# Last latent loop: the sixteen early gate halves start ahead of the first scores, and the second head's weights are split ahead of the loop

## The chip, the cores and the metric

The kernel runs on one core of a Trainium2 chip. The metric is the device time of one execution in microseconds (us); the engines of the core are TensorE (PE, matmuls), VectorE (DVE), ScalarE (ACT), GpSimd (POOL) and SyncE (SP, whose queue issues the loads of the weights). They run side by side, each through its own list in order, and wait for one another on semaphores.

## The reference

Two layers of a diffusion backbone work on 256 context tokens and 256 latent tokens of width 1024. Each layer is half a SwiGLU block, a mixing block, and half a SwiGLU block again. The mixing block, cut to what matters:

```python
px = split_proj(modulate(rms_norm(x, norm_g[l, 1]), mx[3], mx[4]) @ w_in[l])   # q, k, v, latents, fourier, gates
yd_x = diff_out(diff_attend(...))                      # differential attention, 4 heads
ym_x = merge_heads(mla_attend(qn, qr, kn, kr, vm))     # latent attention, 8 heads
yf_x = fourier_mix(px[6])
def merge_branches(pg, yd, ym, yf, w_bd, w_bm, w_bf, w_o):
    g = jax.nn.sigmoid(pg.reshape(pg.shape[:-1] + (N_BRANCHES, D_MODEL)))
    merged = g[..., 0, :] * (yd @ w_bd) + g[..., 1, :] * (ym @ w_bm) + g[..., 2, :] * (yf @ w_bf)
    return merged @ w_o
```

In the last layer only the latent tokens go on, so attention has 256 queries and 512 keys for each head, and the gate projection `pg` (24 tiles of 128 columns) is needed for the latent tokens alone.

## The kernel before

Every product of two matrices is done as three: each operand is split into a high part and a low part, and TensorE adds high times high, high times low and low times high (lines 567 to 569). The weights come in a fixed list of *units*. A unit is loaded by one DMA that SP issues (L487) into one of two buffers `w_raw`, alternating; ScalarE casts each of its two halves to the high part `w_hi` (`round_half`, L1143); VectorE subtracts that from the raw half to get the low part `w_lo` (`split_half`, L1702); then TensorE may use the half. There are two buffers at each of these places too. So the load of unit u is issued once unit u-2 has been split by VectorE, and the cast of a half of unit u also waits until TensorE has used that half of unit u-2.

This change is about the loop of the latent attention (`mla_attention`) in the last layer. It goes over 16 *items*, two query tiles of 128 for each of 8 heads. TensorE's step t of the loop issues, in this order: the scores of item t+2 (L985 to L987, `scores`), the transposes of the probabilities of item t-2 (L867), the outputs of item t-3 (L997, `token_outputs`, called PV below), one half of a *gate unit* (`gate_piece`: 24 matmuls of 256 columns, one of sixteen tiles of the gate projection, done early here), and at every second step the query and key projection of a head (`mla_head`). On ScalarE step t is: the exponential of item t's scores (L1351), the copy of a finished gate half out of PSUM (L1502), the copy of the transposed probabilities (L1508), the high parts of a new head's keys and queries (L1485, L1490), and casts of weights (L1143). On VectorE: the negative maximum of item t's scores (L2064), the reciprocal of a sum (L2205), the scaling of an output (L2212, which frees the one PSUM bank that the outputs use), the rotary embedding of a head's queries (L2109 to L2111), the low parts of its keys and queries (L2182, L2191; the latter releases the scores of that head on TensorE), and splits of weights (L1702).

Which unit is which is told by two tables, numbered from the start of the stage: `A_UK[1]` gives the unit with the weights of each of the eight heads (two halves of 384 and 256 columns), and `A_GATE` those of the eight gate units (two halves of 1024). `gate_at(l, t)` says which gate half (numbered n, 0 to 15) step t of TensorE works on; ScalarE and VectorE ask for `gate_at(l, t - 1)` at their own step t, and cast and split the same half of the unit two further on. `head_at(l, t)` gives the head whose projection step t does; the last layer does head 1 ahead of the loop and heads 2 to 7 at t = 0, 2, ..., 10. `step_at` says at which step ScalarE and VectorE cast and split a unit ahead.

Before the change the gate halves are n = t-1, at steps 1 to 16; the loop goes to step 18. In the words below S0, S1, ... are the scores of item 0, 1, ...; PV0, PV1, ... its outputs; "unit 15" is number 15 of the two tables.

## Time and profile before

| | us |
|---|---|
| median of 3 runs | 2210.54 |
| lowest, highest | 2209.74, 2216.17 |
| the execution that was profiled | 2211.97 |
| its span, first to last instruction | 2209.9 |
| TensorE busy in the span | 2141.5 (97%) |
| VectorE, ScalarE busy | 1390.2, 866.4 |
| mean granted TensorE clock, 1 is full | 0.993 |

The span is the time from the first to the last instruction of the profiled execution; what lies around it is 2.1 us. Busy times are sums of instruction durations with overlaps taken once. A row of the timeline has the start in us from the beginning of the span, the length, the engine and line, the operation with what it writes and reads, how many are merged in the row, and in brackets the idle time of the engine just before with the instruction that ended it.

### The profile page before, as it was taken

The numbers are of one execution on the slowest core, as the hardware profiler recorded it, in microseconds if no ns is written. First come the engines' busy times: TensorE is split into PE (matmuls) and PEld (weight loads), VectorE is DVE, ScalarE is ACT, GpSimd is POOL, SyncE is SP. The second block draws the span as 40 slices with busy tenths as digits, with TensorE's granted clock in tenths as the row PEclk, the third lists the DMA queues.
The fourth block names the chain that finished last, engine by engine and source line by source line (L and its number), as shares of the span: only waits on it lengthen the run. The fifth ranks groups of instructions, "written<-read, shape, count | busy, mean of one in ns | idle before, by whom it ended". The sixth has DMA issues, their size and how long they took to land.

```text
span 2209.9 us, 30348 instructions
## 1 busy us (share of the span) xinstructions
PE 2141.5 (97%) x12124; PEld 1862.9 (84%) x12124; DVE 1390.2 (63%) x2378; ACT 866.4 (39%) x1490; POOL 67.7 (3%) x78
## 2 busy tenths in 40 slices
PE   6999999999999999999999999999999999998998
PEld 3888888987888888888888898888888888998998
DVE  5789986675563334566877556676648565566554
ACT  3321223545463223532222352222236555545444
POOL 0000001000000000100000100000010000000001
PEclk9999999999999999999999999999999999999999
DMA  6545554321212222334544334365423123254453
GB/s 268 202 169 180 209 185 134 138 77 32 60 66 96 100 92 75 115 133 144 185 160 155 122 112 143 124 216 202 150 98 134 65 92 142 83 178 173 174 195 125
DMA packets 75947, 304.07 MB, mean 138 GB/s; under 512 B 7456, under 2 KB 15392, under 8 KB 59168
## 3 DMA queue, kind: packets, MB, share of 16 engines
q1 hardware_dynamic: 56800, 234.79, 30.8%
q10 hardware_dynamic: 19008, 67.35, 8.5%
q8 instruction: 96, 1.57, 0.3%
q14 instruction: 43, 0.35, 0.0%
HBM read 297.92 MB, written 4.19 MB: 137 GB/s over the span
## 4 chain that ended last, share of the span: by engine, by line
PE 67%; DVE 3%; ACT 3%; DMA 1%; issue 1%; DVEq 0%; ACTq 0%
PE ps L567 20%; PE ps L569 20%; PE ps L568 20%; DVE w_lo L1702 2%; PE ps L997 1%; ACT w_hi L1143 1%; PE ps L867 1%; PE ps L1051 1%; PE ps L853 0%; DMA w_raw<-in_merge 0%; PE ps L1041 0%; PE ps L875 0%; PE ps L855 0%; PE ps L856 0%; PE ps L627 0%
## 5 line engine op out<-in xcount | busy, mean ns | idle before, releaser
L567 PE MATMUL ps<-xn_hi,w_hi 128*128 128x512 f32 (+1 forms) x2336 | 821.0, 351 | 24.1 <-DVE xn_lo L1857 7.6
L1143 ACT CAST w_hi<-w_raw 128x1024 fp32r<-128x1024 f32 (+5 forms) x516 | 443.6, 871 | 1002.8 <-PE ps L569 651.1
L1702 DVE TENSOR_TENSOR w_lo<-w_raw,w_hi 128x1024 fp32r<-128x1024 f32 (+5 forms) x516 | 515.9, 1005 | 489.4 <-ACT w_hi L1143 487.3
L569 PE MATMUL ps<-xn_lo,w_hi 128*128 128x512 f32 (+1 forms) x2336 | 810.8, 347 | 0.0
L568 PE MATMUL ps<-xn_hi,w_lo 128*128 128x512 f32 (+1 forms) x2336 | 810.5, 347 | 0.0
L567 PEld LDWEIGHTS ps<-xn_hi,w_hi 128*128 128x128 f32 x2336 | 444.6, 190 | 85.0 <-issue 20.1
L569 PEld LDWEIGHTS ps<-xn_lo,w_hi 128*128 128x128 f32 x2336 | 444.2, 190 | 55.0
L568 PEld LDWEIGHTS ps<-xn_hi,w_lo 128*128 128x128 f32 x2336 | 444.8, 190 | 52.8
L567 PE MATMUL ps<-split_scratch,w_hi 128*128 128x512 f32 (+1 forms) x1036 | 361.7, 349 | 2.0 <-DVE scratch L2322 1.4
L569 PE MATMUL ps<-split_scratch,w_hi 128*128 128x512 f32 (+1 forms) x1036 | 359.0, 347 | 0.0
L568 PE MATMUL ps<-split_scratch,w_lo 128*128 128x512 f32 (+1 forms) x1036 | 359.0, 347 | 0.0
L1748 DVE SCALAR_TENSOR_TENSOR scratch<-ada_w,c_columns,scratch 128x512 f32<-128x512 f32 x392 | 271.3, 745 | 2.8
L567 PEld LDWEIGHTS ps<-split_scratch,w_hi 128*128 128x128 f32 x1036 | 196.3, 189 | 26.2 <-DVE scratch L2322 2.0
L569 PEld LDWEIGHTS ps<-split_scratch,w_hi 128*128 128x128 f32 x1036 | 196.2, 189 | 24.4
L568 PEld LDWEIGHTS ps<-split_scratch,w_lo 128*128 128x128 f32 x1036 | 196.3, 189 | 23.4
L2012 DVE TENSOR_TENSOR scratch<-scratch,ps 128x512 f32<-128x512 f32 (+1 forms) x88 | 54.5, 620 | 132.2 <-PE ps L569 113.9
L1645 POOL TENSOR_TENSOR scratch<-scratch 128x512 f32<-128x512 f32 (+1 forms) x42 | 46.0, 1096 | 1541.3 <-ACT scratch L1290 1514.6
L1936 DVE SCALAR_TENSOR_TENSOR x_res<-ps,gate_half,x_res 128x256 f32<-128x256 f32 x120 | 53.4, 478 | 43.1 <-PE ps L569 42.6
L2064 DVE TENSOR_REDUCE score_negmax<-ps 128x1 f32<-128x512 f32 (+3 forms) x72 | 53.2, 741 | 3.4 <-PE ps L987 1.9
L2016 DVE TENSOR_TENSOR split_scratch<-scratch,split_scratch 128x512 fp32r<-128x512 f32 (+1 forms) x88 | 54.3, 617 | 0.0
L1248 ACT CAST split_scratch<-scratch 128x512 fp32r<-128x512 f32 (+1 forms) x88 | 49.7, 565 | 11.4 <-DVE scratch L2012 11.2
L1351 ACT ACTIVATE scratch<-ps,score_negmax 128x512 f32<-128x512 f32 (+1 forms) x48 | 29.1, 613 | 55.6 <-DVE score_negmax L2064 28.9
(179 smaller groups left out, 1575.8 us busy)
## 6 DMA issues: line engine op xcount, KB each, us to landing
w_raw<-in_up SPq DMA_DIRECT2D x88, 1024.0 KB, 4.8
ada_w<-in_ada ACTq DMA_DIRECT2D x128, 512.0 KB, 4.4
w_raw<-in_dn SPq DMA_DIRECT2D x32, 768.0 KB, 4.7
w_raw<-in_merge SPq DMA_DIRECT2D x32, 768.0 KB, 4.3
w_raw<-in_dn SPq DMA_DIRECT2D x32, 640.0 KB, 4.3
w_raw<-in_proj SPq DMA_DIRECT2D x20, 1024.0 KB, 4.7
w_raw<-in_wout SPq DMA_DIRECT2D x16, 512.0 KB, 3.6
w_raw<-in_gate SPq DMA_DIRECT2D x8, 1024.0 KB, 4.8
```

What stands on the lines that cost most here:

```text
L567: nc.tensor.matmul(out, w_hi, hi, start=first, stop=False)
L568: nc.tensor.matmul(out, w_lo, hi, start=False, stop=False)
L569: return nc.tensor.matmul(out, w_hi, lo, start=False, stop=last)
L1143: nc.scalar.copy(wh[:, u % 2, h, 0:w], raw[:, u % RAW, h, 0:w]).then_inc(hi_ready, 1)
L1248: nc.scalar.copy(hh[:, fl, cols], ht[:, b, cols]).then_inc(hhi_ready, 1)
L1645: nc.gpsimd.tensor_tensor(acc[:, cols], acc[:, cols], sq[:, j % 2, cols], ALU.add).then_inc(acc_ready, 1)
L1702: nc.vector.tensor_tensor(wl[:, u % 2, h, 0:w], raw[:, u % RAW, h, 0:w], wh[:, u % 2, h, 0:w].bitcast(F32), ALU.subtract).then_inc(split_r ...
L1748: ins = nc.vector.scalar_tensor_tensor(out=total, in0=w, scalar=column, in1=total, op0=ALU.mult, op1=ALU.add)
L1936: ins = nc.vector.scalar_tensor_tensor(out=xt, in0=ps[:, 2 * (q % 2), st], scalar=g, in1=xt, op0=ALU.mult, op1=ALU.add)
L2012: nc.vector.tensor_tensor(ht[:, b, cols], sil[:, b, cols], ps[:, 2 * (q % 2) + 1, cols], ALU.mult).then_inc(psum_free, 1)
L2016: nc.vector.tensor_tensor(hl[:, fl, cols], ht[:, b, cols], hh[:, fl, cols].bitcast(F32), ALU.subtract).then_inc(h_ready, 1)
L2064: nc.vector.tensor_reduce(nm[:, a % 4, 0:n], src, axis=AX_X, op=ALU.max, negate=True).then_inc(negmax_ready, 1)
```

## The change

Two tables and the order of work in the last layer's loop change. Gate units and head units trade places, so that the first gate unit comes between head 1's and head 2's weights (unit 15), and each later gate unit stands one place further up until the last two. The first gate half now runs ahead of S0, the second between S1 and the loop, steps 1 to 14 do n = t+1, and steps 15 and 16 do none. ScalarE and VectorE cast and split head 2's unit (now 16) ahead of the loop, and the helper `gate_at` gives them work at their steps -1 and 0: the copy of halves 0 and 1 out of PSUM, and the casts and splits of the two halves of unit 17 (now the second gate unit).

```diff
--- before.py
+++ after.py
@@ -63,8 +63,8 @@
 
 ROPES = [("q", 0), ("k", 0), ("q", 1), ("k", 1), ("q", 2), ("q", 3), ("k", 2), ("k", 3)]
 A_Q23, A_K23, A_V, A_L, A_F, A_KVV = 2, 3, 4, 6, 9, 12
-A_UK = [[11, *range(14, 21)], [11, 14, 15, 17, 19, 21, 23, 25]]
-A_GATE = [16, 18, 20, 22, 24, 26, 27, 28]
+A_UK = [[11, *range(14, 21)], [11, 14, 16, 18, 20, 22, 24, 26]]
+A_GATE = [15, 17, 19, 21, 23, 25, 27, 28]
 EARLY = 2 * len(A_GATE)
 EVACS = ["q01.0", "q01.1", "k01.0", "k01.1", "q23.0", "q23.1", "k23.0", "k23.1", "v0.0", "v0.1", "v1.0", "v1.1",
          "L0.0", "L0.1", "L1.0", "L1.1", "L2.0", "F0.0", "F0.1", "F1.0", "F1.1", "kvv0.0", "kvv0.1", "kvv1.0", "kvv1.1"]
@@ -117,10 +117,10 @@
             add(kind, n, w, 0)
         for h in range(1, MLA_HEADS):
             add("uk", 1, (QC * P, KVC * P), 0)
-            if l == DEPTH - 1 and h >= 2:
+            if l == DEPTH - 1:
                 add("gate", 1, (1024, 1024), 0)
         early = EARLY if l == DEPTH - 1 else 0
-        add("gate", early // 2 and 2, (1024, 1024), 0)
+        add("gate", 1 if early else 0, (1024, 1024), 0)
         mark(("merge", l))
         add("br", early // 2, (512, 512))
         add("merge", DC * NB - early, (1024, 512))
@@ -450,8 +450,8 @@
 
         def gate_at(l, t):
 
-            n = t - 1
-            return (att(l, A_GATE[n // 2]), n % 2, n) if l == DEPTH - 1 and 0 <= n < EARLY else None
+            n = t + 2 if t < 0 else t + 1
+            return (att(l, A_GATE[n // 2]), n % 2, n) if l == DEPTH - 1 and t and 0 <= n < EARLY else None
 
         def merge_pieces(l):
 
@@ -999,8 +999,12 @@
                                                start=(kc == 0), stop=(kc == nk // P - 1))
                     ins.then_inc(pv_done, 1)
 
+                if gate_at(l, -2) is not None:
+                    gate_piece(*gate_at(l, -2))
                 scores(0)
                 scores(1)
+                if gate_at(l, -1) is not None:
+                    gate_piece(*gate_at(l, -1))
                 for t in range(len(items) + 3):
                     if t + 2 < len(items):
                         scores(t + 2)
@@ -1476,7 +1480,7 @@
                 round_unit(att(l, A_UK[l][1]))
                 take_values(l, "kvv1.0")
                 take_values(l, "kvv1.1")
-                round_unit(att(l, A_UK[l][2]))
+                round_unit(att(l, A_UK[l][1] + 1))
 
             def head_keys(l, h):
                 if h >= 2:
@@ -1493,6 +1497,8 @@
             def mla_attention(l):
                 items, pairs = item_list(l, MLA_HEADS)
                 a0, g0 = done["item"], done["pair"]
+                if l == DEPTH - 1:
+                    round_unit(att(l, A_UK[l][2]))
                 for t in range(-1, len(items) + 2):
                     if 0 <= t < len(items):
                         scores_exp(a0 + t, (B_S + t % 3,), [Pm[:, t % 3]], items[t][4], a0 + t - 2 if t >= 3 else 0)
@@ -1514,7 +1520,7 @@
                     if gate_at(l, t - 1) is not None:
                         u, h, _ = gate_at(l, t - 1)
                         round_half(u + 2, h)
-                    if step_at(l, t, "round") is not None:
+                    if step_at(l, t, "round") is not None and (l < DEPTH - 1 or step_at(l, t, "round") > 1):
                         round_unit(att(l, A_UK[l][step_at(l, t, "round")]) + 2)
                 done["item"] += len(items)
                 done["pair"] += len(items)
@@ -2168,7 +2174,7 @@
                 head_keys(l, 0)
                 head_queries(l, 0)
                 split_unit(att(l, A_UK[l][1]))
-                split_unit(att(l, A_UK[l][2]))
+                split_unit(att(l, A_UK[l][1] + 1))
 
             def mla_rope(l, h):
 
@@ -2196,6 +2202,8 @@
                 items, pairs = item_list(l, MLA_HEADS)
                 a0, g0 = done["item"], done["pair"]
                 inverted = []
+                if l == DEPTH - 1:
+                    split_unit(att(l, A_UK[l][2]))
                 for t in range(-1, len(items) + 4):
                     if 0 <= t < len(items):
                         negmax(a0 + t, (B_S + t % 3,), items[t][4])
@@ -2221,7 +2229,7 @@
                     if gate_at(l, t - 1) is not None:
                         u, h, _ = gate_at(l, t - 1)
                         split_half(u + 2, h)
-                    if step_at(l, t, "split") is not None:
+                    if step_at(l, t, "split") is not None and (l < DEPTH - 1 or step_at(l, t, "split") > 1):
                         split_unit(att(l, A_UK[l][step_at(l, t, "split")]) + 2)
                 done["item"] += len(items)
                 done["pair"] += len(items)
```

VectorE, around the loop's start, before. The rows begin with the splits of units 14 and 15, ahead of the loop, and go to the negative maximum of item 1; the last L1702 row is unit 16 (`w_lo` low parts, `score_negmax` the maxima, `rope_tmp` and `ps` the rotary embedding, `split_scratch` the low parts of a head's keys and queries).

```order
L1702 TENSOR_TENSOR w_lo<-w_raw,w_hi 128x384
L1702 TENSOR_TENSOR w_lo<-w_raw,w_hi 128x256
L1702 TENSOR_TENSOR w_lo<-w_raw,w_hi 128x384
L1702 TENSOR_TENSOR w_lo<-w_raw,w_hi 128x256
L2064 TENSOR_REDUCE score_negmax<-ps 128x1
L2109 TENSOR_TENSOR rope_tmp<-ps,rope_m 32x256
L2110 TENSOR_TENSOR ps<-ps,rope_m 32x256
L2111 TENSOR_TENSOR ps<-ps,rope_tmp 32x256
L2182 TENSOR_TENSOR split_scratch<-ps,split_scratch 64x512
L2191 SCALAR_TENSOR_TENSOR split_scratch<-ps,split_scratch 96x256
L1702 TENSOR_TENSOR w_lo<-w_raw,w_hi 128x1024 x2
L2064 TENSOR_REDUCE score_negmax<-ps 128x1
```

The same place after the change, from the split of unit 15 on:

```order
L1708 TENSOR_TENSOR w_lo<-w_raw,w_hi 128x1024 x2
L1708 TENSOR_TENSOR w_lo<-w_raw,w_hi 128x384
L1708 TENSOR_TENSOR w_lo<-w_raw,w_hi 128x256
L1708 TENSOR_TENSOR w_lo<-w_raw,w_hi 128x1024
L2070 TENSOR_REDUCE score_negmax<-ps 128x1
L2115 TENSOR_TENSOR rope_tmp<-ps,rope_m 32x256
L2116 TENSOR_TENSOR ps<-ps,rope_m 32x256
L2117 TENSOR_TENSOR ps<-ps,rope_tmp 32x256
L2188 TENSOR_TENSOR split_scratch<-ps,split_scratch 64x512
L2197 SCALAR_TENSOR_TENSOR split_scratch<-ps,split_scratch 96x256
L1708 TENSOR_TENSOR w_lo<-w_raw,w_hi 128x1024
L2070 TENSOR_REDUCE score_negmax<-ps 128x1
```

Between the splits ahead of the loop and the first negative maximum there is now a split of 1024 columns, that of unit 17's first half; the other half comes behind head 1's queries.

ScalarE at the same place, before: from the casts of unit 15 to the exponential of item 1.

```order
L1143 CAST w_hi<-w_raw 128x384
L1143 CAST w_hi<-w_raw 128x256
L1351 ACTIVATE x_res,prob_sum<-ps,score_negmax 128x512
L1485 CAST split_scratch<-ps 64x512
L1490 ACTIVATE split_scratch<-ps 96x256
L1143 CAST w_hi<-w_raw 128x1024 x2
L1351 ACTIVATE x_res,prob_sum<-ps,score_negmax 128x512
```

After, from the casts of unit 15 to the exponential of item 1:

```order
L1147 CAST w_hi<-w_raw 128x1024 x2
L1147 CAST w_hi<-w_raw 128x384
L1147 CAST w_hi<-w_raw 128x256
L1508 COPY ada_w<-ps 128x256
L1147 CAST w_hi<-w_raw 128x1024
L1355 ACTIVATE x_res,prob_sum<-ps,score_negmax 128x512
L1508 COPY ada_w<-ps 128x256
L1489 CAST split_scratch<-ps 64x512
L1494 ACTIVATE split_scratch<-ps 96x256
L1147 CAST w_hi<-w_raw 128x1024
L1355 ACTIVATE x_res,prob_sum<-ps,score_negmax 128x512
```

The copy of gate half 0 and the cast of unit 17's first half now come ahead of the first exponential (L1355 here), and the copy of gate half 1 ahead of head 1's keys (L1489).

VectorE at the loop's end, before: from the split of the last step but four to the last two outputs.

```order
L1702 TENSOR_TENSOR w_lo<-w_raw,w_hi 128x512
L2064 TENSOR_REDUCE score_negmax<-ps 128x1
L2205 RECIPROCAL prob_rsum<-prob_sum 128x1
L2212 TENSOR_SCALAR x_res<-ps,prob_rsum 128x64
L1702 TENSOR_TENSOR w_lo<-w_raw,w_hi 128x512
L2205 RECIPROCAL prob_rsum<-prob_sum 128x1
L2212 TENSOR_SCALAR x_res<-ps,prob_rsum 128x64
L1702 TENSOR_TENSOR w_lo<-w_raw,w_hi 128x512
L2212 TENSOR_SCALAR x_res<-ps,prob_rsum 128x64
L1702 TENSOR_TENSOR w_lo<-w_raw,w_hi 128x512
L2212 TENSOR_SCALAR x_res<-ps,prob_rsum 128x64 x2
```

After, from the same negative maximum on to the last outputs:

```order
L1708 TENSOR_TENSOR w_lo<-w_raw,w_hi 128x512
L2070 TENSOR_REDUCE score_negmax<-ps 128x1
L2213 RECIPROCAL prob_rsum<-prob_sum 128x1
L2220 TENSOR_SCALAR x_res<-ps,prob_rsum 128x64
L1708 TENSOR_TENSOR w_lo<-w_raw,w_hi 128x512
L2213 RECIPROCAL prob_rsum<-prob_sum 128x1
L2220 TENSOR_SCALAR x_res<-ps,prob_rsum 128x64 x4
```

The last split of the loop now stands ahead of the last four scalings (L2220), where before one split stood ahead of each of the scalings but the last.

## Rows read from the trace of the kernel before

**Rows 1.** Page, busy time of the engines.

```profile
PE 2141.5 (97%) x12124; PEld 1862.9 (84%) x12124; DVE 1390.2 (63%) x2378; ACT 866.4 (39%) x1490; POOL 67.7 (3%) x78
```

**Rows 2.** Timeline of PE at the start of the last layer's loop.

```profile
1798.44 0.40 PE L985 MATMUL ps<-split_scratch 96*128 96x512 f32 x1
...
1799.14 0.40 PE L985 MATMUL ps<-split_scratch 96*128 96x512 f32 x1
...
1802.53 0.50 PE L985 MATMUL ps<-split_scratch 96*128 96x512 f32 x1 [2.54 <-DVE split_scratch L2191]
...
1810.82 0.39 PE L567 MATMUL ps<-xn_hi,w_hi 128*128 128x256 f32 x1 [0.16 <-ACT ada_w L1502]
```

**Rows 3.** Timeline of ACT at the same place and two heads on.

```profile
1796.66 0.82 ACT L1143 CAST w_hi<-w_raw 128x384 fp32r<-128x384 f32 x2
...
1800.74 0.56 ACT L1485 CAST split_scratch<-ps 64x512 fp32r<-64x512 f32 x1
...
1810.40 0.36 ACT L1502 COPY ada_w<-ps 128x256 f32<-128x256 f32 x1
...
1825.89 1.05 ACT L1143 CAST w_hi<-w_raw 128x1024 fp32r<-128x1024 f32 x1 [1.80 <-DMA w_raw<-in_gate]
```

**Rows 4.** Timeline of DVE at the same place and two heads on.

```profile
1799.34 0.69 DVE L2064 TENSOR_REDUCE score_negmax<-ps 128x1 f32<-128x512 f32 x1 [1.24 <-PE ps L987]
...
1802.81 2.36 DVE L1702 TENSOR_TENSOR w_lo<-w_raw,w_hi 128x1024 fp32r<-128x1024 f32 x2 [0.34 <-ACT w_hi L1143]
...
1826.97 1.23 DVE L1702 TENSOR_TENSOR w_lo<-w_raw,w_hi 128x1024 fp32r<-128x1024 f32 x1 [4.19 <-ACT w_hi L1143]
```

**Rows 5.** Timeline of SP's queue: loads of weights.

```profile
1787.38 2.74 SPq L487 DMA_DIRECT2D w_raw<-in_uk  x2
1794.80 0.34 SPq L487 DMA_DIRECT2D w_raw<-in_gate  x1
...
1821.15 0.33 SPq L487 DMA_DIRECT2D w_raw<-in_gate  x1
```

**Rows 6.** The tile in_gate: loads of gate units, issue to landing.

```profile
DMA to landing us min/median/max: 4.7/4.8/6.5
```

**Rows 7.** Timeline of PE over the loop's last five steps.

```profile
1890.84 0.60 PE L867 MATMUL ps<-ident,x_res 128*128 128x128 f32 x4
1891.28 1.00 PE L997 MATMUL ps<-scratch 128*128 128x64 f32 x8
...
1895.05 0.60 PE L867 MATMUL ps<-ident,x_res 128*128 128x128 f32 x4
...
1902.06 1.08 PE L997 MATMUL ps<-scratch 128*128 128x64 f32 x8 [1.36 <-DVE x_res L2212]
1902.97 1.05 PE L1025 MATMUL ps<-ident,x_res 128*128 128x128 f32 x8
```

**Rows 8.** Timeline of DVE over the same steps.

```profile
1893.30 0.27 DVE L2212 TENSOR_SCALAR x_res<-ps,prob_rsum 128x64 f32<-128x64 f32 x1
...
1901.63 0.28 DVE L2212 TENSOR_SCALAR x_res<-ps,prob_rsum 128x64 f32<-128x64 f32 x1
1903.24 0.28 DVE L2212 TENSOR_SCALAR x_res<-ps,prob_rsum 128x64 f32<-128x64 f32 x1 [1.33 <-PE ps L997]
```

**Rows 9.** Timeline of PE behind three of its waits.

```profile
1876.33 1.75 PE L997 MATMUL ps<-scratch 128*128 128x64 f32 x8 [1.93 <-DVE x_res L2212]
...
1881.73 0.40 PE L985 MATMUL ps<-split_scratch 96*128 96x512 f32 x1
...
2002.85 1.02 PE L639 MATMUL ps<-mean_weights_x,scratch 128*128 128x4 f32 x4 [4.32 <-POOL scratch L1645]
```

**Rows 10.** Windows: start:end, length, PE busy, granted clock, DMA share, GB/s.

```profile
1800.00:1804.00 4.00, 1.47 (x9) 1.00 0.42 159
1876.00:1880.00 4.00, 3.67 (x18) 0.57 0.64 252
2004.00:2008.00 4.00, 2.24 (x8) 0.50 0.90 317
```

## The prediction, made before the changed kernel had run

> **What bounds the kernel now.** I read the page's busy times first: TensorE works 97% of the span [rows 1], so a stretch can only be worth what TensorE stands idle in it, and moving its work about changes the time by the idle time that goes or comes. Next I read TensorE's timeline over the last layer's loop, from the first scores at 1798.44 to the transposes behind the last output at 1902.97, and looked only at the rows with a bracket. There is one wait of 2.54 us ahead of S2 and one of 0.16 ahead of the second gate half [rows 2], one of 1.93 at step 12 and one of 1.36 ahead of the last output [rows 7, 9]. In between, PV waits a little at every second step. All these waits end with VectorE or ScalarE, not with a load. Then I followed those two engines and SP's queue at the places where the order changes. The reader should see in them who stands ahead of whom, since each engine works its list strictly in order.
>
> Durations that I use: one item's scores 0.70 us (1798.44 to 1799.14) [rows 2]; transposes 0.44 (1890.84 to 1891.28), one PV 0.91 (1902.06 to 1902.97), and a step of transposes, PV and a gate half 4.21 (1890.84 to 1895.05), so a gate half is 4.21 - 0.44 - 0.91 = 2.86 us [rows 7].
>
> **The start of the loop.** What the change wants to fill is the wait ahead of S2. Before, head 1's projection ends at 1798.44, S0 and S1 follow, and S2 starts at 1802.53, 3.19 us after VectorE begins the first negative maximum at 1799.34 [rows 2, 4]: rotary embedding, keys and queries of head 1 lie in between. Now step by step:
> - Unit 15 is now a gate unit. Its load is the second of the row at 1787.38, out by 1790.1 [rows 5]; the longest landing of such a load is 6.5 us [rows 6], so it is there by 1796.6, when ScalarE comes to it at 1796.66 [rows 3]. Of 1024 columns, VectorE starts the split 1.08 us after ScalarE starts the cast (1825.89 to 1826.97) and needs 1.23 for one and 2.36 for two [rows 3, 4]. The first half is thus ready at 1796.66 + 1.08 + 1.23 = 1798.97, and with 0.15 from VectorE to TensorE (1901.63 + 0.28 to 1902.06) [rows 7, 8] gate half 0 starts at 1799.12, 0.68 late. It ends at 1801.98, S0 and S1 at 1803.38, gate half 1 at 1806.24.
> - The second half is split at 1797.74 + 2.36 = 1800.10. Only then may SP issue the load of unit 17 (same buffer). Before, a gate load issued at 1821.15 let its cast start at 1825.89, 4.74 later [rows 3, 5], so this cast starts near 1804.86. The last load ahead of it, of unit 16, still goes out at 1794.80, with two table loads behind it, and they are long through.
> - ScalarE and VectorE now have the cast and the split of unit 17's first half **ahead** of item 0's exponential and negative maximum. VectorE starts that split at 1804.86 + 1.08 = 1805.94, and the maximum at 1805.94 + 1.18 = 1807.12. S2 comes 3.19 later, 1810.31, and a little later still since the copy of gate half 1 (0.36 [rows 3]) now stands ahead of head 1's keys; the rotary embedding runs beside it, so between 0 and 0.36, and I take 0.2: S2 at 1810.5.
> - Before, S2 plus the two gate halves that now come ahead of it would be 1802.53 + 5.72 = 1808.25. **The start loses 2.26 us**: the wait ahead of S2 is not filled, it grows from 2.54 to 1810.51 - 1806.24 = 4.27, and is now put down to a load. The unknown is the landing, 4.7 to 6.5 [rows 6]: 0 to 1.8 more.
>
> Splitting head 2's weights ahead of the loop (0.8 us on ScalarE, as for the unit cast at 1796.66 [rows 3], and about as much on VectorE) costs nothing: both would otherwise stand waiting for unit 17's load. It gives nothing either, since head 2's projection did not wait before. Without that cover it would cost those 0.8.
>
> **The middle.** The wait of 0.16 for the copy of a gate half goes, since the previous gate half is now copied long before. At steps 3 to 11 the kinds and sizes of the casts, splits and loads are the same as before at the same step, with other unit numbers; three splits of 1024 columns still stand together at step 11, so the 1.93 us [rows 9] stay. At steps 12 and 13 the splits are of 512 columns instead of 1024, and the loads of the units behind go out earlier; nobody waits for either there, so they count nothing. If this cover is wrong, the cost is a wait as at step 12, up to 1.5 once.
>
> **The end.** Steps 15 and 16 lose their gate halves. Let T be the end of the last one (before: of the one before the last two, 1890.84). The output bank is single, so a PV waits for the scaling of the previous one: from PV start to PV start 1903.24 - 1902.06 + 0.28 + 0.15 = 1.61 us [rows 7, 8]. After the change PV12 is at T + 0.44; its scaling stands behind the last split, as it did before at 1893.30 with 0.27 [rows 8], T + 2.73; so PV13 at T + 2.88, its end at 3.79, the last transposes to 4.23, PV14 at 4.49, PV15 at 6.10, done at T + 7.01. Before, it was 1902.97 - 1890.84 = 12.13 with two gate halves in it, 6.41 without. **The end loses 0.60 us.** The 1.36 us wait goes, since its split is gone, but three shorter ones take its place. Were no split in the way, PV13 would start at T + 2.05 and the end would gain 0.2; that bounds it from below.
>
> **The clock.** At 1876.33, behind 1.93 us of idling, the granted clock was 0.57 in the mean of four us [rows 10], in part 1.2 and in part 2.4 GHz; PV and a gate half took 1881.73 - 1876.33 = 5.40 instead of 0.91 + 2.86 = 3.77 [rows 7, 9], which costs 1.6 us. Behind the 2.54 us ahead of S2 it stayed at 1.00; behind 4.32 us at 2002.85 it was 0.50 throughout [rows 9, 10]. A wait of 4.27 is nearest to that last one, so I take a fall there, priced at the 1.6 of the other (bounds 0 and 1.6, since a fall within the wait is partly hidden).
> The Trainium skill, page "TensorE: Matmul & The Clock Gate", Part 1, says that the clock knows only two rates and that an idle stretch drops it to half until work has gone on for a while. By that rule the new wait costs beyond its own length, and the sum is 4.3; if the two waits are taken at their length alone, it is 2.7.
>
> **Sum.** 2.26 - 0.16 + 0.60 + 1.6 = 4.3 us slower. The profiled execution's own time was 2211.97, span 2209.9; after the change that one would be about 2216.3. The median of the runs is 1.4 lower than the profiled one, 2210.54, so the forecast for it is **2214.8 us**. That is 0.19%, and about 0.3% (6.6 us) is what a measurement of this kernel can tell from no change.
>
> **The rivals.**
> - *The clock does not fall.* For it: it stayed full behind 2.54 us [rows 10]. Sum 2.7, time 2213.2; if the fall at step 12 is missed as well because the phases move, 2211.6.
> - *The load is not on the path.* For it: before, no wait of TensorE in this loop ended with a load. Then S2 waits for gate half 1's own end at 1806.24, its copy (0.36 and some 0.2 to pass on), and the 1.79 from head 1's keys to S2 (1800.74 to 1802.53 [rows 2, 3]): 1808.6, still 0.3 behind. Total 0.3 - 0.16 + 0.6 = 0.8, time 2211.3. Against it: the cast's place ahead of the exponential, in the order shown with the change.
> - *The gap is filled as laid out and the end costs nothing.* At most 2.7 us of idling and the 1.6 of the fall at step 12 go: 2206 to 2208. Against it: both chains above. Even this is within 0.3%.
> - *Slower beyond 0.3%: unit 17's load lands late.* Its place is ScalarE's cast ahead of the first exponential; every us of landing beyond 4.74 is one us at the end. At 6.5, the longest gate load [rows 6], the time is 2216.5; from 4.74 + 6.6 - 4.3 = 7.1 on it is beyond 0.3%, 2217.2 and more. For it: such a landing did occur, and nothing hides this one. Against it: their median is 4.8.
>
> **Chances.** Forecast 0.46; clock does not fall 0.22; load not on the path 0.12; gap filled 0.08; late load 0.12. Leaving out the gap filled and the far part of the late load puts the range at 2209.5 to 2218.5. Slower beyond 0.3% comes from the late load and from a fall at both places with it: 0.11. Faster by that much needs more idling to go than the loop has at its start: 0.03. The rest, 0.86, is no change that can be told.
>
> **What the profile after would show.** Right: a wait of about 0.7 ahead of gate half 0; one near 4.3 ahead of S2; ScalarE's cast of unit 17's first half ended by a load of in_gate at about 1804.9; the wait at step 12 still 1.9; three waits of 0.3 to 1.1 in the last steps and the last output's wait short; the last layer's loop ends 2.7 later, or 4.3 with a granted clock below 1 near 1810. Wrong: S2 by 1808.6, which would mean that the load does not rule; or new waits at steps 3 to 14, which would mean that the middle is not the same.

## The result, and the profile after

In 18 runs of each on the same chips the changed kernel took 2215.38 us in the median (2213.37 to 2220.74) and the kernel before 2212.59 (2208.76 to 2216.43). The ratio is 1.0013, with a 95% interval of 1.0007 to 1.0019: slower by 2.9 us, between 1.5 and 4.2, which lies inside the 0.3% named as what a measurement can tell from no change. In these runs the median before is 2 us above that of the three runs that the prediction had; so forecasts are compared here as differences. The execution that was profiled after the change took 2213.37 us, the fastest of its 18; the one before took 2211.97.

TensorE's busy time is what it was [rows 1]:

```profile
PE 2142.1 (97%) x12124; PEld 1863.8 (84%) x12124; DVE 1389.9 (63%) x2378; ACT 867.1 (39%) x1490; POOL 67.4 (3%) x78
```

The timeline of TensorE after the change, over the same loop (start, length, engine, line, what it does, and in brackets the idle time before it). Line numbers of TensorE's loop are those of before up to the inserted calls; the transposes behind the last output are L1029.

```profile
1797.40 0.36 PE L567 MATMUL ps<-xn_hi,w_hi 128*128 128x256 f32 x1 [0.51 <-DVE w_lo L1708]
...
1808.79 0.50 PE L985 MATMUL ps<-split_scratch 96*128 96x512 f32 x1 [4.03 <-DVE split_scratch L2197]
...
1830.31 1.08 PE L997 MATMUL ps<-scratch 128*128 128x64 f32 x8 [0.47 <-DVE x_res L2220]
...
1883.72 1.15 PE L997 MATMUL ps<-scratch 128*128 128x64 f32 x8 [1.94 <-DVE x_res L2220]
...
1889.07 0.40 PE L985 MATMUL ps<-split_scratch 96*128 96x512 f32 x1
...
1898.19 0.60 PE L867 MATMUL ps<-ident,x_res 128*128 128x128 f32 x4
...
1901.05 1.08 PE L997 MATMUL ps<-scratch 128*128 128x64 f32 x8 [0.87 <-DVE x_res L2220]
...
1904.29 1.08 PE L997 MATMUL ps<-scratch 128*128 128x64 f32 x8 [0.54 <-DVE x_res L2220]
...
1905.20 1.05 PE L1029 MATMUL ps<-ident,x_res 128*128 128x128 f32 x8
```

Against [rows 2] and [rows 7]: gate half 0 waits 0.51 us for its weights; S2 waits 4.03 instead of 2.54; the wait at every second step is still 0.47 and that at step 12 still 1.94, with slow work behind it (1883.72 to 1889.07 for a PV and a gate half, 5.35 us, against 5.40 before [rows 9]); from the transposes of step 15 to those behind the last output it is 1905.20 - 1898.19 = 7.01 us, with waits of 0.87 and 0.54 in it.

What S2 waits for is told by three other timelines, ScalarE's first, then VectorE's, then SP's queue:

```profile
1800.53 0.37 ACT L1508 COPY ada_w<-ps 128x256 f32<-128x256 f32 x1 [2.88 <-PE ps L569]
...
1803.24 1.05 ACT L1147 CAST w_hi<-w_raw 128x1024 fp32r<-128x1024 f32 x1 [2.34 <-DMA w_raw<-in_gate]
...
1806.18 0.69 ACT L1355 ACTIVATE x_res<-ps,score_negmax 128x512 f32<-128x512 f32 x1 [1.89 <-DVE score_negmax L2070]
...
1806.86 0.36 ACT L1508 COPY ada_w<-ps 128x256 f32<-128x256 f32 x1
```

```profile
1804.32 1.22 DVE L1708 TENSOR_TENSOR w_lo<-w_raw,w_hi 128x1024 fp32r<-128x1024 f32 x1 [5.13 <-ACT w_hi L1147]
...
1805.46 0.68 DVE L2070 TENSOR_REDUCE score_negmax<-ps 128x1 f32<-128x512 f32 x1
```

```profile
1798.41 0.33 SPq L487 DMA_DIRECT2D w_raw<-in_gate  x1
```

ScalarE copies gate half 0 at 1800.53 and then waits 2.34 us for the load that SP issued at 1798.41; the cast starts 4.83 later, VectorE's split at 1804.32 after 5.13 us of idling, the first negative maximum at 1805.46, and S2 3.33 us behind that (3.19 before, so the copy of gate half 1 ahead of head 1's keys adds 0.14).

The granted clock in three windows (start and end, length, TensorE's busy time and count, then the clock, 1 being full; last the DMA share and GB/s):

```profile
1808.00:1812.00 4.00, 3.21 (x13) 0.69 0.20 35
1884.00:1888.00 4.00, 4.00 (x24) 0.57 0.35 131
1900.00:1904.00 4.00, 2.77 (x22) 1.00 0.38 131
```

It falls right behind the 4.03 us and again at step 12, as it did there before [rows 10]. In the last steps it is full.

To compare kernels I use one stretch, since TensorE's work ahead of it and behind it is the same in all of them: from the second tile of the kv weights to the transposes behind the last output. Its start in TensorE's timeline, before and after:

```profile
1793.01 0.38 PE L853 MATMUL ps<-w_hi,split_scratch 128*128 128x256 f32 x1 [0.59 <-ACT scratch L1381]
```

```profile
1791.29 0.38 PE L853 MATMUL ps<-w_hi,split_scratch 128*128 128x256 f32 x1 [0.59 <-ACT scratch L1385]
```

It takes 109.96 us before (1793.01 to 1902.97) and 113.91 after (1791.29 to 1905.20): 3.95 us more in the profiled executions. Their whole spans differ by less, 2211.6 - 2209.9 = 1.7 us, since the same work outside the stretch took 2099.9 us in the one and 2097.7 in the other. Over the twelve profiles it took 2097.7 to 2101.9 (span less stretch). So one execution's whole time can't show an effect of this size; the stretch can, and the medians tell what it comes to.

Each ratio below comes from runs beside runs of the kernel before in the same set; the waits, the stretch and the clock come from one profiled execution of each kernel.

| kernel | stretch | wait at S2 | wait at step 12 | clock fell behind | ratio to before, interval |
|---|---|---|---|---|---|
| before | 109.96 | 2.54 | 1.93 | step 12 | |
| after | 113.91 | 4.03 | 1.94 | S2, step 12 | 1.0013, 1.0007 to 1.0019 |
| e1 cast behind | 110.56 | 1.98 | 1.94 | step 12 | 0.9999, 0.9990 to 1.0009 |
| e2 copy behind too | 108.35 | none | 1.94 | nowhere | 0.9991, 0.9982 to 1.0001 |
| e3 half load | 110.86 | 2.48 | 1.94 | step 12 | one run |
| e4 tail | 113.01 | 3.99 | 1.94 | S2, step 12 | 1.0008, 0.9999 to 1.0017 |
| e5 spread | 111.05 | 3.89 | none | S2 | 1.0009, 0.9999 to 1.0019 |
| e6 filled | 110.83 | 0.80 | 1.94 | nowhere | 1.0002, 0.9993 to 1.0012 |
| e7 all three mended | 106.47 | none | none | nowhere | 0.9977, 0.9968 to 0.9986 |
| e8 before, spread | 107.93 | 2.54 | none | S2 | 0.9979, 0.9970 to 0.9988 |
| e9 e7 with an earlier copy | 105.71 | none | none | nowhere | 0.9972, 0.9961 to 0.9983 |
| e10 after again | 113.74 | 3.86 | 1.94 | S2, step 12 | 1.0009, 1.0000 to 1.0018 |

### The profile page after: what moved, and what is told of

The parts are those of the page before. It is cut to its first block, busy times and chain, and to the rows that moved or that the text cites. A ratio compares the mean times of both kernels' runs of the same rounds, so it can differ in the third digit from the quotient of the medians.

```text
span 2211.6 us, 30348 instructions
## 1 busy us (share of the span) xinstructions
PE 2142.1 (97%) x12124; PEld 1863.8 (84%) x12124; DVE 1389.9 (63%) x2378; ACT 867.1 (39%) x1490; POOL 67.4 (3%) x78
## 4 chain that ended last, share of the span: by engine, by line
PE 68%; DVE 3%; ACT 3%; DMA 1%; issue 1%; DVEq 0%; ACTq 0%
PE ps L567 20%; PE ps L568 20%; PE ps L569 20%; DVE w_lo L1708 2%; PE ps L997 1%; ACT w_hi L1147 1%; PE ps L867 1%; PE ps L1055 1%; PE ps L853 0%; PE ps L1045 0%; PE ps L875 0%; PE ps L856 0%; PE ps L855 0%; PE ps L627 0%; PE ps L985 0%
## 5 line engine op out<-in xcount | busy, mean ns | idle before, releaser
L1355 ACT ACTIVATE scratch<-ps,score_negmax 128x512 f32<-128x512 f32 (+1 forms) x48 | 29.2, 613 | 55.6 <-DVE score_negmax L2070 28.9
```

## The experiments

**The start: what holds S2.** Three kernels, each made from the changed one. e1 takes the load out of the way of the first negative maximum:

```diff
 # ScalarE's loop; VectorE's the same with split_half
-                    if gate_at(l, t - 1) is not None:
+                    if gate_at(l, t - 1) is not None and t >= 0:
                         u, h, _ = gate_at(l, t - 1)
+                        if t == 0:
+                            round_half(u + 2, 0)
                         round_half(u + 2, h)
```

> The changed kernel, but ScalarE casts and VectorE splits the first half of unit 17 behind head 1's keys and queries (step 0) instead of at step -1, ahead of item 0's exponential and negative maximum. Theory (the wait ahead of S2 is the load of unit 17, standing in order ahead of the first negative maximum): the load leaves the path, VectorE's first maximum starts 1.2 us after S0 does, and S2 waits only for the copy of gate half 1 and what follows it, 1.93 us from that copy's start to S2 plus 0.2, so the wait falls from 4.03 to about 2.1 us and the loop, from the end of head 1's projection to the transposes behind the last output, from 108.5 to about 106.6, or 105.3 if the clock stays full as well. Rival (the wait is head 1's own chain of rotary embedding, keys and queries, whatever stands ahead of it): the wait stays at 4.0.

TensorE's timeline of e1, ahead of S2:

```profile
1807.80 0.50 PE L985 MATMUL ps<-split_scratch 96*128 96x512 f32 x1 [1.98 <-DVE split_scratch L2199]
```

1.98 us instead of 4.03, and the clock stayed full there. What is left is the copy of gate half 1 that stands ahead of head 1's keys. e2 moves that too:

```diff
-                    if gate_at(l, t - 1) is not None:
+                    if gate_at(l, t - 1) is not None and t != 0:
                         u, h, n = gate_at(l, t - 1)
                         used(u, h)
                         nc.scalar.copy(early_gates[:, n, :], ps[:, B_GATE, LAT]).then_inc(gate_taken, 1)
...
                         head_queries(l, step_at(l, t, "queries"))
+                    if gate_at(l, t - 1) is not None and t == 0:
+                        u, h, n = gate_at(l, t - 1)
+                        used(u, h)
+                        nc.scalar.copy(early_gates[:, n, :], ps[:, B_GATE, LAT]).then_inc(gate_taken, 1)
```

> As e1, and the copy of gate half 1 out of PSUM also stands behind head 1's keys and queries on ScalarE. Theory (two things stand in order ahead of head 1's chain: the load, and the copy that waits for gate half 1): the chain of 3.19 us from the first maximum now runs wholly beside gate half 1, and the wait ahead of S2 is 0 to 0.2 us; the clock stays at 2.4 GHz there; the loop takes 108.5 - 4.0 - 1.3 = 103.2 us, 1.3 less than before the change, and the time is 2211 us or 0.06% below before. Rival (the copy costs only its own 0.36 us): 0.3 below e1, wait 1.8.

TensorE's timeline of e2, the first waits behind gate half 0:

```profile
1813.76 0.50 PE L985 MATMUL ps<-split_scratch 96*128 96x512 f32 x1 [0.22 <-DVE split_scratch L2203]
...
1816.23 0.39 PE L567 MATMUL ps<-xn_hi,w_hi 128*128 128x256 f32 x1 [1.07 <-ACT ada_w L1508]
```

VectorE's timeline of e2, the two splits of step 0, item 1's maximum and item 2's:

```profile
1808.23 2.36 DVE L1714 TENSOR_TENSOR w_lo<-w_raw,w_hi 128x1024 fp32r<-128x1024 f32 x2 [1.78 <-ACT w_hi L1147]
1810.50 0.69 DVE L2076 TENSOR_REDUCE score_negmax<-ps 128x1 f32<-128x512 f32 x1
...
1814.43 0.68 DVE L2076 TENSOR_REDUCE score_negmax<-ps 128x1 f32<-128x512 f32 x1
```

There is no wait ahead of S2 any more, so the theory of the two things in order holds. But two casts and splits of 1024 columns at step 0 make item 1's and item 2's maxima late, and 1.29 us come back, 0.22 at S4 (1813.76) and 1.07 at gate half 3 behind it. The stretch is 108.35, near the 113.91 - 4.0 - 1.3 = 108.6 that the theory gives with the clock fall at S2 gone and the one at step 12 kept. That is luck: the 1.29 came back, and the fall at step 12, worth some 1.5 us (see the clock below), stayed away too, though its wait is there. With that fall e2's stretch would be about that of the kernel before. e3 keeps the order of the changed kernel and leaves out the second half of unit 17's load, so that gate half 3 is computed from other weights:

```diff
+                    if u == att(DEPTH - 1, A_GATE[1]):
+                        dst, src = dst[:, 0:1], src[:, 0:1]
                     sp.dma_start(dst, src).then_inc(raw_loaded[slot], 16)
```

> The changed kernel, but the load of unit 17 brings only its first half, 512 KB instead of 1024 (gate half 3 is computed from other weights). Theory (landing of this load is on the path, us for us): loads of 512 KB land in 3.6 us instead of 4.8, so the wait ahead of S2 falls from 4.03 to about 2.9 us, with all else as in the changed kernel. Rival (ScalarE's and VectorE's own work ahead of the first maximum is the cause, not the landing): the wait stays at 4.0.

Timelines of SP's queue, ScalarE and TensorE in e3:

```profile
1799.15 0.33 SPq L489 DMA_DIRECT2D w_raw<-in_gate  x1
```

```profile
1802.43 1.05 ACT L1149 CAST w_hi<-w_raw 128x1024 fp32r<-128x1024 f32 x1 [0.79 <-DMA w_raw<-in_gate]
```

```profile
1807.98 0.50 PE L987 MATMUL ps<-split_scratch 96*128 96x512 f32 x1 [2.48 <-DVE split_scratch L2199]
```

From issue to cast it is 3.28 us instead of 4.83, 1.55 less, and the wait ahead of S2 falls by 4.03 - 2.48 = 1.55 too: each microsecond of the landing is one of the wait. The gain is larger than the 1.2 expected, since this load landed in 3.3 us and not in 3.6.

**The clock.** e6 gives TensorE work in the wait, with a result that nobody reads:

```diff
+                if l == DEPTH - 1:
+                    for _ in range(14):
+                        nc.tensor.matmul(ps[:, 5, :], xnh[:, 0, LAT.start:LAT.start + P], xnh[:, 0, :], start=True, stop=True)
                 for t in range(len(items) + 3):
```

> The changed kernel with 14 more matmuls of 512 columns, whose result nobody reads, between the second gate half and S2, some 3.2 us of TensorE inside its wait of 4.03. Theory (the granted clock falls at S2 because TensorE stood idle ahead of it): the wait shrinks to about 0.8 us of idling, S2 starts when it did (12.05 us behind the end of head 1's projection), the granted clock stays at 1.00 from S2 on, and S2 to the first output of step 12 takes 73.6 us instead of 74.9, so that the kernel is about 1.3 us faster than with the change alone. Rival (the fall comes whatever TensorE does, or costs nothing): no difference.

TensorE's timeline of e6, and its granted clock in two windows:

```profile
1810.66 0.50 PE L985 MATMUL ps<-split_scratch 96*128 96x512 f32 x1 [0.80 <-DVE split_scratch L2200]
...
1884.05 1.07 PE L997 MATMUL ps<-scratch 128*128 128x64 f32 x8 [1.94 <-DVE x_res L2223]
```

```profile
1809.00:1813.00 4.00, 3.20 (x18) 1.00 0.00 0
1884.00:1888.00 4.00, 3.95 (x33) 1.00 0.38 132
```

The idling shrinks to 0.80 and the clock stays full. From S2 to the PV of step 12 it takes 1884.05 - 1810.66 = 73.39 us, against 1883.72 - 1808.79 = 74.93 after the change: the fall behind S2 costs 1.54 us. The fall at step 12 stayed away as well, with the same wait of 1.94 in front: from that PV to the end it is 19.97 us against 21.48, so that fall costs 1.51. The rival is refuted for the first place. Over all ten runs of e6 the mean granted clock was 0.9931, against 0.9917 in the 29 runs of the changed kernel (with e10), which bears it out; the ratio alone, 1.0002 with 0.9993 to 1.0012, does not part e6 from the changed kernel. Why the second fall went isn't shown: e2 lost it without the added matmuls, while e1 and e3, which also had no fall at S2, kept it.

**The end.** e4 moves one split of VectorE behind the scaling of an output:

```diff
                                                 rr[:, (a0 + t - 4) % 8, 0:1], None, ALU.mult).then_inc(o_ready, 1)
+                    if gate_at(l, t - 2) is not None and gate_at(l, t - 2)[2] == EARLY - 1:
+                        split_half(gate_at(l, t - 2)[0] + 2, 1)
...
-                        u, h, _ = gate_at(l, t - 1)
-                        split_half(u + 2, h)
+                        u, h, n = gate_at(l, t - 1)
+                        if n < EARLY - 1:
+                            split_half(u + 2, h)
```

> The changed kernel, but VectorE splits the last half of the loop (second half of unit 30) behind the scaling of the output at step 16 instead of ahead of it. Theory (in the last steps the scaling of PV12 stands behind that split, and the rest is the chain of single outputs, 1.61 us from PV start to PV start): the wait of 0.87 ahead of PV13 falls to 0.1 or less with 0.3 to 0.5 left ahead of the others, and from the transposes of step 15 to those behind the last output it is 6.2 us instead of 7.01. Rival (the end is bound by the copies of the transposed probabilities on ScalarE): 7.0 as before.

TensorE's timeline of e4 over the last steps:

```profile
1900.16 0.60 PE L867 MATMUL ps<-ident,x_res 128*128 128x128 f32 x4
...
1902.14 1.08 PE L997 MATMUL ps<-scratch 128*128 128x64 f32 x8
...
1903.76 1.07 PE L997 MATMUL ps<-scratch 128*128 128x64 f32 x8
...
1905.38 1.08 PE L997 MATMUL ps<-scratch 128*128 128x64 f32 x8 [0.54 <-DVE x_res L2220]
...
1906.29 1.05 PE L1029 MATMUL ps<-ident,x_res 128*128 128x128 f32 x8
```

The wait of 0.87 is gone, the last three PVs start 1.62 apart, and from step 15's transposes it is 6.13 us, 0.88 less. That is within the noise of the runs' ratio and only the trace shows it.

**Step 12.** e5 spreads the last casts and splits of the loop over steps 11 to 15, on ScalarE (shown) and VectorE alike:

```diff
+        SPREAD = {11: [(27, 1)], 12: [(28, 0)], 13: [(28, 1), (29, 0)], 14: [(29, 1), (30, 0)], 15: [(30, 1)]}
...
+                    if l == DEPTH - 1 and t in SPREAD:
+                        for u, h in SPREAD[t]:
+                            round_half(att(l, u), h)
+                        continue
```

> The changed kernel, but the casts and splits of the last gate unit (28) leave step 11, where three of 1024 columns stand together, for steps 12 and 13, and those of units 29 and 30 follow at steps 13 to 15. Theory (the wait of 1.94 at step 12 is the third and second of these splits, 2.3 us on VectorE ahead of the scaling that frees the output bank): the wait at step 12 goes, a new one of about 0.5 comes at step 14, and the granted clock stays at 2.4 GHz through the end of the loop; the loop is 1.4 us shorter by the waits, and 2.9 where the changed kernel had the clock fall at step 12. The wait of 4.03 ahead of S2 stays. Rival (the wait at step 12 comes from the load of unit 28): it stays near 1.9.

TensorE's timeline of e5, its first two waits behind step 10:

```profile
1891.61 1.08 PE L999 MATMUL ps<-scratch 128*128 128x64 f32 x8 [0.23 <-DVE x_res L2226]
...
1897.25 0.63 PE L869 MATMUL ps<-ident,x_res 128*128 128x128 f32 x4 [0.23 <-ACT scratch L1516]
```

The 1.94 is gone whole, and 0.23 comes back at step 14 and 0.23 ahead of step 16's transposes, so the splits of step 11 are what the wait at step 12 came from. The stretch is 2.86 us shorter than after the change, some 1.4 by the waits and the rest, about the 1.5 of a fall, by the clock. The runs do not bear this gain out: the ratio, 1.0009 with 0.9999 to 1.0019, does not tell e5 from the changed kernel, and the profiled execution was the fastest of its ten, 2211.07 against a median of 2215.41. The mean granted clock of the ten was 0.9910, lower than the changed kernel's 0.9917; where it fell in the others isn't recorded.

**Versions that beat both.** e7 joins the edits of e2, e4 and e5 on the changed kernel, with one half of unit 17 at step 0 and the other at step 1 (only this part is shown, ScalarE's; VectorE's is the same with split_half):

```diff
-                        round_half(u + 2, h)
+                        round_half(u + 2, 0 if t == 0 else h)
+                    if l == DEPTH - 1 and t == 1:
+                        round_half(att(l, 17), 1)
```

> The changed kernel with its start mended as in e2 (cast and split of unit 17 and the copy of gate half 1 behind head 1's keys and queries), but with only one half of unit 17 at step 0 and the other at step 1, the end mended as in e4 and the last unit's splits spread as in e5. Theory (the waits are separate and each goes with its cause): no wait of TensorE over 0.6 us from the end of head 1's projection on, none at S4 or at the next gate half, and the clock at 1.00 throughout the loop. From the start of the kv weights' second tile to the transposes behind the last output e2 took 108.4 us; this one takes 1.3 less at steps 1 and 2, 1.4 less at step 12 and 0.8 less at the end, 104.9, against 110.0 before the change: some 5 us faster than before, 0.2%. Rival (waits that go come back elsewhere, since VectorE is the bound of the loop): 107 to 108.

Timelines of TensorE and ScalarE in e7:

```profile
1814.89 0.39 PE L569 MATMUL ps<-xn_hi,w_hi 128*128 128x256 f32 x1 [1.98 <-ACT ada_w L1510]
```

```profile
1813.80 0.69 ACT L1357 ACTIVATE x_res<-ps,score_negmax 128x512 f32<-128x512 f32 x1 [1.98 <-DVE score_negmax L2082]
...
1814.48 0.36 ACT L1510 COPY ada_w<-ps 128x256 f32<-128x256 f32 x1
```

The stretch is 106.47 us, between theory and rival. The new wait of 1.98 ahead of gate half 3 is the copy of gate half 2 (L1510), which stands behind item 2's exponential, whose maximum is late because of the splits at step 1. e9 puts the copy first at that step (against e7):

```diff
+                    if gate_at(l, t - 1) is not None and t == 2:
+                        u, h, n = gate_at(l, t - 1)
+                        used(u, h)
+                        nc.scalar.copy(early_gates[:, n, :], ps[:, B_GATE, LAT]).then_inc(gate_taken, 1)
                     if 0 <= t < len(items):
                         scores_exp(a0 + t, (B_S + t % 3,), [Pm[:, t % 3]], items[t][4], a0 + t - 2 if t >= 3 else 0)
-                    if gate_at(l, t - 1) is not None and t != 0:
+                    if gate_at(l, t - 1) is not None and t not in (0, 2):
```

> As e7, but the copy of gate half 2 stands ahead of item 2's exponential at ScalarE's step 2. Theory (e7's new wait of 1.98 us ahead of gate half 3 is this copy, standing behind an exponential whose negative maximum is late, though gate half 2 was long done): the wait goes or is below 0.2, and the stretch from the start of the kv weights' second tile to the transposes behind the last output falls from 106.5 to about 104.5 us, against 110.0 before the change; ratio to before about 0.997. Rival (VectorE is the bound there, so the wait moves to S5 or the next output): 106 and more.

TensorE's timeline of e9:

```profile
1822.26 0.39 PE L569 MATMUL ps<-xn_hi,w_hi 128*128 128x256 f32 x1 [0.94 <-ACT ada_w L1514]
...
1827.43 1.08 PE L999 MATMUL ps<-scratch 128*128 128x64 f32 x8 [0.90 <-DVE x_res L2236]
```

The 1.98 went, but 0.94 came at a later gate half and the next PV waits 0.90 instead of 0.47. The stretch is 105.71, a gain of 0.76 over e7. The theory held for the place and not for what follows it: item 2's maximum is still late behind the splits of step 1. The ratio, 0.9972, is the lowest here, though its interval overlaps e7's and e8's.

e8 leaves the change out and only spreads the casts and splits of the kernel before (ScalarE's part; VectorE's is the same with its splits):

```diff
+        SPREAD = {11: [(26, 1)], 12: [(27, 0)], 13: [(27, 1)], 14: [(28, 0)], 15: [(28, 1), (29, 0)], 16: [(29, 1)]}
...
+                    if l == DEPTH - 1 and t > 10:
+                        for u, h in SPREAD.get(t, ()):
+                            round_half(att(l, u), h)
+                        continue
...
+                if l == DEPTH - 1:
+                    round_unit(att(l, 30))
```

> The kernel before, with the tables unchanged, but the casts and splits of its last gate units spread over steps 11 to 16, and those of unit 30 behind the loop. Theory (the 1.93 us at step 12 and the 1.36 ahead of the last output come from splits ahead of the scaling of an output): both fall below 0.5, the clock stays full at step 12, and the loop is 1.93 + 1.36 - 0.8 + 1.5 = 4.0 us shorter than before; the wait of 2.54 ahead of S2 stays. Rival (it is the gate halves at steps 15 and 16 that hold the end up): 1.36 stays.

TensorE's timeline of e8, and its clock behind S2:

```profile
1803.62 0.79 PE L987 MATMUL ps<-split_scratch 96*128 96x512 f32 x1 [2.54 <-DVE split_scratch L2199]
...
1813.15 0.40 PE L987 MATMUL ps<-split_scratch 96*128 96x512 f32 x1
...
1901.11 1.08 PE L999 MATMUL ps<-scratch 128*128 128x64 f32 x8 [0.54 <-DVE x_res L2220]
```

```profile
1803.00:1807.00 4.00, 3.38 (x13) 0.50 0.00 0
```

The waits of 1.93 and 1.36 are gone but for 0.54 ahead of the last output. In this execution the clock fell behind the 2.54 us ahead of S2, as it had not in the profile before [rows 10]: S2 to S4 takes 1813.15 - 1803.62 = 9.53 us. The row of S4 in the kernel before's timeline of TensorE is

```profile
1809.35 0.40 PE L985 MATMUL ps<-split_scratch 96*128 96x512 f32 x1
```

so from S2, at 1802.53 [rows 2], it took 6.82 there with the same work in between, 2.71 less. Even so the stretch is 107.93, and this execution was the slowest of e8's eleven, 2211.64 against a median of 2207.90. The ratio, 0.9979, cannot be told from e7's or e9's. Most of what they gain over before (0.21% of 0.28% by the ratios) is therefore to be had without the change.

**The changed kernel again**, in the last set:

> The changed kernel once more, beside the others on the same chip. Theory: the waits repeat to 0.1 us (0.51, about 4.0, 0.47 five times less one, 1.94, 0.87, 0.54), since they come from the order and from durations; what differs from one execution to another is where the granted clock falls, worth 1.5 us each. Ratio to before 1.001 to 1.002.

TensorE's timeline, ahead of S2:

```profile
1809.23 0.50 PE L985 MATMUL ps<-split_scratch 96*128 96x512 f32 x1 [3.86 <-DVE split_scratch L2197]
```

All waits repeat to 0.2 us and the stretch to 0.2; the clock fell at the same two places.

## Why the prediction was right

- **Sign and place.** The change was forecast to make the wait that it fills longer, and it did. S2's wait was forecast at 4.27 and is 4.03; counted from the start of the stretch, S2 comes 7.98 us later (9.52 before, 17.50 after); less two gate halves of 2.86 that is 2.26, the number of the prediction. The unknown in it, the landing, came out close to the 4.74 that was taken (4.83 from issue to cast), and not at the 6.5 that was possible. e1 and e3 show the cause, ScalarE and VectorE waiting in order for unit 17's load ahead of the first maximum, and e2 shows the rest of the wait to be the copy of gate half 1.
- **Gate half 0** was forecast 0.68 late behind the projection; it waits 0.51, and that is 0.67 from where it could have started, since a wait is counted from the modelled end of a matmul, 0.16 behind the next one's start.
- **Head 2's weights ahead of the loop** cost nothing, as said: VectorE idles 5.13 us behind them for the load. That they give nothing wasn't tried alone.
- **The middle** was forecast unchanged: 0.47 and 1.94 repeat. The wait of 0.16 for a gate half's copy went, as said, but this term was sized too small. From S4 to S5, with the same work in between, it took 6.90 us before (1809.35, shown with e8, to 1816.25) and 6.48 after. TensorE's timeline, before and then after:

```profile
1816.25 0.40 PE L985 MATMUL ps<-split_scratch 96*128 96x512 f32 x1
```

```profile
1817.15 0.40 PE L985 MATMUL ps<-split_scratch 96*128 96x512 f32 x1
...
1823.63 0.40 PE L985 MATMUL ps<-split_scratch 96*128 96x512 f32 x1
```

So 0.42 us went where 0.16 was counted. The prediction took the price of the wait from its bracket, and the bracket leaves out part of it.

- **The end** was forecast at 7.01 us and took 7.01; e4 shows the split in it, with 6.13 against the 6.2 of the lower bound. The last output's wait, forecast short, is 0.54. Two waits are shown in the last steps and not the three forecast: the one ahead of PV14 is too short to be marked.
- **The clock** fell behind the longer wait in the profile, as taken, and cost 1.54 (forecast 1.6). For the stretch the terms as measured make 2.26 - 0.42 + 0.60 + 1.54 = 3.98, and 3.95 was measured.
- **The median** is where the sum is off: 4.3 was forecast and 2.8 measured (1.5 to 4.2 by the ratio's interval). The term that was too large is the clock's. It was priced as one fall more than in the kernel before, from one profile of it. Over the runs the mean granted clock is 0.9917 in 29 runs of the changed kernel and 0.9917 in 75 of the kernel before (those of the sets of e1, e4 and e9). A thousandth of it is 2.2 us of the span, so the clock takes no more from the one than from the other, give or take some 0.9 us, an estimate from the spread of these runs. Where the kernel before has its other falls isn't shown; e8, with the start unchanged, had one ahead of S2 that cost 2.7, but in its slowest run. Without the clock the measured terms make 2.26 - 0.42 + 0.60 = 2.4, and the medians differ by 2.8.
- **Luck.** The forecast for the median, 2214.8, is 0.6 from the 2215.38 measured because two errors nearly cancel: the median before was taken 2.05 too low, from three runs, and the change 1.5 too large.
- **The rivals.** "The load is not on the path" is refuted by e3. Its time for S2, 2.36 us behind gate half 1, was tried by e1: a wait of 1.98. "Gap filled" is reached by e2 for S2 alone, since 1.29 us come back behind it; its median is 2.1 us below that of before, short of the 2.5 to 4.5 that this rival gave, and its ratio, 0.9991 with 0.9982 to 1.0001, is within 0.3%. The late load did not occur in the profiles. "The clock does not fall" is refuted by both profiles of the changed kernel, but its sum, 2.7, is the one that the medians bear out.

## What to carry to other kernels

Work put into a stall brings its helpers with it: the cast, the split, the copy and the load of what it uses take places in the order of other engines, and if one of them stands ahead of the very chain that ends the stall, the stall grows. So for each moved piece ask what its engines must do for the *next* one, how late the load of that can be, and put these behind the chain. And look first at the waits that need no moving: spreading the casts and splits of the last steps gave 0.21% here without touching TensorE's order (e8), while the change lost 0.13%. Before pricing a fall of the clock from one profile of each kernel, compare the mean granted clock over many runs of both.

## What the runs showed of the hardware that was not expected

A wait of 1.93 to 1.94 us at step 12, with the same work around it, is followed by a fall of the granted clock in six of eight kernels (before, after, e1, e3, e4, e10) and not in two (e2, e6). Waits of 3.9 to 4.0 ahead of S2 are followed by one in four of four (after, e4, e5, e10), the 2.54 there in one of two (e8, not before), the 2.48 of e3 and the 1.98 of e1 there not, and the 1.98 of e7 at gate half 3 not. So the length of the wait alone does not tell. That idling brings the fall was tried ahead of S2 only (e6). A fall cost 1.5 us twice and 2.7 once, with waits of 1.9 to 4.0 in front. The Trainium skill, page "TensorE: Matmul & The Clock Gate", Part 1, says that the number of matmuls at the low clock at a kernel's start differs from run to run of the same kernel; no run here looks at the start alone, but in the middle of the kernel the traces agree that the place and the price differ. The profiled executions lay up to 4.3 us from their kernel's median (e5; after 2.0, e7 2.7, e8 3.7), which is more than the whole effect of the change.
